# Regrouping the sample state updates of a hybrid decoder step and reordering the weight prefill of its even layer

## The chip, the cores and the metric

The kernel runs on one core of a Trainium2 chip. The metric is the device time of one execution in microseconds; three runs of the kernel before took 1033.07, 1034.30 and 1034.56 us.

## The reference, cut to what matters

Two decoder layers act on 256 prompt tokens and 32 sample tokens (8 sequences of 4). Layer 0 has attention and a gated DeltaNet with 4 heads; its state per sample sequence and head, 128 x 128, is an output. A mixture of 32 experts follows each mixer.

```python
def step(S, xs):                               # gated DeltaNet, one chunk
    w_v_c, w_k_c, qk_c, q_dec_c, k_dec_c, gl = xs
    v_new = w_v_c - jnp.einsum('nhcd,nhde->nhce', w_k_c, S)
    o = jnp.einsum('nhcd,nhde->nhce', q_dec_c, S) + jnp.einsum('nhij,nhje->nhie', qk_c, v_new)
    S = S * gl[..., None, None] + jnp.einsum('nhcd,nhce->nhde', k_dec_c, v_new)
    return S, o
...
out = jnp.einsum('nlc,cd->nld', mixed, w_out)  # even mixer: output projection
...
hg = jnp.einsum('nld,edf->nlef', h, w_gate)    # hierarchical MoE, 32 experts
hu = jnp.einsum('nld,edf->nlef', h, w_up)
act = jax.nn.silu(hg) * hu * gates.astype(h.dtype)[..., None]
return jnp.einsum('nlef,efd->nld', act, w_down)
```

## The kernel before

Weights of 1 MB each pass through a ring of 20 slots in SBUF; the even mixer uses slots 0 to 7 for its own weights and the rest as work space, so that the expert weights of the first mixture layer are prefilled as the work space falls free. Slots 8 and 9 hold the sample state S0, whose new value is stored to DRAM by one transfer of ScalarE's queue. Two experts' up weights have homes in old constants outside the ring, in nine tiles. All weight loads are issued in order by one queue (sync), which waits on semaphores between them. The eight state updates (one TensorE matmul into PSUM bank 6 or 7 and one VectorE addition each) lie between the pieces of the output projection. The expert turns take four experts at a time; the first turn does its gates, then its ups, for which it needs the homes, and frees ring slots for refills as it goes.

Of the kernel before, what the change touches and what calls it, by code (L numbers as in the profile page):

```python
# [7 lines left out]
ALU = mybir.AluOpType  # L8
# [14 lines left out]
HB, DB = 4, 128  # L23
# [20 lines left out]
MSLOTS, RSLOTS = 3 * QE, 20  # L44
# [30 lines left out]
def build(nc, t):  # L75

    ctx = ExitStack()
    with ctx:
# [3 lines left out]
        s = Named({n: ctx.enter_context(nc.semaphore(n)) for n in SEMS})  # L82
# [4 lines left out]
        ps = ctx.enter_context(nc.psum_tensor("ps", [P, 8, 512], F32))  # L87
# [65 lines left out]
        def wk(off, *dims):  # L153
# [6 lines left out]
            if len(dims) == 3:  # L160
# [30 lines left out]
        mixT = hT  # L191

        S0 = wk(0, NB * HB, P)
# [8 lines left out]
        vexp = wk(A, NB, P)  # L202
# [11 lines left out]
        k4, dq4 = wk(5632, P), wk(5760, TS)  # L214
# [34 lines left out]
        homes = [(cst[:, 512:1536], 4), (work[:, M + 384:M + 1408], 4), (lfp[:, :, :, :].rearrange("p a b c -> p (a b c)"), 2),  # L249
                 (cst[:, 0:256], 1), (neg2[:, :], 1), (wsm[:, :, :].rearrange("p k c -> p (k c)"), 1),  # L250
                 (lvl[:, :, :].rearrange("p a b -> p (a b)")[:, 608:864], 1),
                 (cs27[:, :, :].rearrange("p c w -> p (c w)")[:, 0:256], 1),
                 (wr[:, 0, :, :].rearrange("p k c -> p (k c)")[:, 0:256], 1)]
# [68 lines left out]
        def cview(u):  # L322
            return ring[:, u % SLOTS, :].rearrange("p (c d) -> p c d", c=2)
# [171 lines left out]
        def _(sp):  # L495
# [46 lines left out]
            def moe_load(layer, r, u, which=None):  # L542
                j = u % MSLOTS
                e = place_of(u, r)
                gates = [gate_no(r, u // MSLOTS, w) for w in range(QE)]
                m = WD if j >= 2 * QE else WG if u in gates else WU
                w = m[layer, e:e + 1] if which is None else m[layer, bass.ds(which, 1)]
                load(moe_slot(r, u), w.rearrange("e (p k) f -> p (e k f)", p=P))
# [29 lines left out]
                if j == 2 * QE or u == 0:  # L578
                    sp.wait_ge(s.dn_ps, past(layer, r, NQ, q))

            def homes_load(layer):
                for i, (tile_, n_pieces) in enumerate(homes):
                    if i == len(homes) - 1:
                        sp.wait_ge(s.rl_ps, 2 * layer + 1)
                    at = sum(n for _, n in homes[:i])
                    for e in range(at // KD, (at + n_pieces - 1) // KD + 1):
                        k0, k1 = max(at - KD * e, 0), min(at + n_pieces - KD * e, KD)
                        c0 = KD * e + k0 - at
                        sp.dma_start(tile_[:, DE * c0:DE * (c0 + k1 - k0)],
                                     WU[layer, e:e + 1].rearrange("e (p k) f -> p (e k f)", p=P)[:, DE * k0:DE * k1])\  # L590
                            .then_inc(s.up_home, 16)

            def fill_even():

                def over_weights(*us):
                    for u in us:
                        even_used(EVEN_UNITS - SLOTS + (u - EVEN_UNITS) % SLOTS)
                        moe_load(0, 0, in_slot[u][0][1])

                over_weights(2, 3, 4, 5)  # L600
                sp.wait_ge(s.dl_oss_ps, 1)
                sp.wait_ge(s.dl_vexp, NB)
                for u in (14, 15, 16, 17):
                    moe_load(0, 0, u)
                over_weights(6, 7, 0)
                sp.wait_ge(s.dl_su, 8)
                for u in (10, 11, 12, 13):
                    moe_load(0, 0, u)
                over_weights(1)
                sp.wait_ge(s.x_new, 3)  # L610
                sp.wait_ge(s.out_misc, 16 * 12)
                for u in range(18, RSLOTS):
                    moe_load(0, 0, u)
                sp.wait_ge(s.s0_stored, 16)
                for u in (8, 9):
                    moe_load(0, 0, u)
                homes_load(0)

            def fill_odd():

                def over_weights(*us):
                    for u in us:
                        odd_used(ODD_UNITS - SLOTS + u)
                        moe_load(1, 0, in_slot[u][0][1])

                sp.wait_ge(s.gm_sum, 6)
                for u in (14, 15):
                    moe_load(1, 0, u)
                over_weights(0)
                sp.wait_ge(s.gm_m, mix_no(NU - 1) + 1)  # L630
                for u in (11, 12, 13, 16):
                    moe_load(1, 0, u)
                sp.wait_ge(s.out_misc, 16 * 13)
                for u in (8, 9, 10):
                    moe_load(1, 0, u)
                over_weights(1, 2, 3)
                moe_load(1, 0, 17)
                over_weights(4, 5, 6, 7)
                sp.wait_ge(s.x_new, 9)
                for u in range(18, RSLOTS):  # L640
                    moe_load(1, 0, u)
                homes_load(1)

            def refill_quarter(layer, u, qr):
                q, j, e = u // MSLOTS, u % MSLOTS, place_of(u)
# [256 lines left out]
        def _(pe):  # L902
            mm = nc.tensor.matmul
# [29 lines left out]
            def out_proj(j, c):  # L933

                if c == 0:
                    wait_even(pe, 14 + j)
                w = cview(14 + j)
                for i in range(2):
                    for hf in range(2):
                        mm(ps[:, 2 * i + hf, :], mixT[:, 2 * j + c, P * i:P * (i + 1)],  # L940
                           w[:, c, 512 * hf:512 * (hf + 1)],
                           start=(j == 0 and c == 0), stop=False)
                if c == 1:
                    for e in range(2):
                        for qr in range(4):
                            last = mm(ps[TS * qr:TS * (qr + 1), 4, 0:QC], mixT[:, 2 * j + e, TP:T],
                                      w[:, e, QC * qr:QC * (qr + 1)],
                                      start=(j == 0 and e == 0), stop=False)
                    last.then_inc(s.w_used, 1)

            def out_last(lhs, w, c0, stop_sem):

                for e in range(2):
                    for qr in range(4):
                        last = mm(ps[TS * qr:TS * (qr + 1), 4, 0:QC], lhs[:, c0 + e, TP:T],
                                  w[:, e, QC * qr:QC * (qr + 1)], start=False, stop=e == 1)
                last.then_inc(stop_sem, 1)
                for b in range(4):
                    for e in range(2):
                        last = mm(ps[:, b, :], lhs[:, c0 + e, P * (b // 2):P * (b // 2 + 1)],  # L960
                                  w[:, e, 512 * (b % 2):512 * (b % 2 + 1)], start=False, stop=e == 1)
                    last.then_inc(stop_sem, 1)
# [430 lines left out]
            def broadcast(h):  # L1393
                mm(ps[:, (5, 6, 7, 5)[h], 0:T], norm_row(h), osr[:, :], start=True,
                   stop=True).then_inc(s.dl_oss_ps, 1)

            def state_change(j):
                q, h = j // HB, j % HB
                if j >= 2:
                    pe.wait_ge(s.dl_su, j - 1)  # L1400
                hs = slice(TS * h, TS * (h + 1))
                mm(ps[:, 6 + j % 2, :], k4[hs, :], vexp[hs, 4 * q:4 * q + 4, :], start=True,
                   stop=True).then_inc(s.dl_su_ps, 1)

            pe.wait_ge(s.dl_st_out, 1)
# [8 lines left out]
            out_proj(1, 1)  # L1414
            pe.wait_ge(s.dl_mixed, 3)
            broadcast(3)
            pe.wait_ge(s.dl_vexp, NB)
            state_change(0)
            state_change(1)
            pe.wait_ge(s.dl_mixed, HB)  # L1420
            out_proj(2, 0)
            state_change(2)
            state_change(3)
            out_proj(2, 1)
            for j in range(4, 8):
                state_change(j)
            wait_even(pe, 17)
            out_last(mixT, cview(17), 6, s.gm_o_ps)


            def moe(layer, n):
# [337 lines left out]
            for ev in V_ORDER:  # L1769
# [3 lines left out]
                elif ev != "s0":  # L1773
                    n, i = ev
# [97 lines left out]
        def _(act):  # L1872
# [223 lines left out]
            A_(osr[:, :], ps[:, 6, 0:T], ACT.Sqrt, scale=1.0 / DB, bias=epsb).then_inc(s.dl_rms, 1)  # L2096
            act.wait_ge(s.dl_st_out, 1)
            act.dma_start(t["delta_prompt"][0, 0].rearrange("h k v -> k h v"), Sp[:, 1]).then_inc(s.out_misc, 16)
            act.wait_ge(s.dl_su, 8)
            act.dma_start(t["delta_sample"][0].rearrange("b h k v -> k (b h) v"), S0[:, :, :]).then_inc(s.s0_stored, 16)  # L2100

            def moe(layer, n_):
                norm_stats(n_)
# [134 lines left out]
        def _(dve):  # L2238
# [352 lines left out]
            for j in range(8):  # L2591
                q, h = j // HB, j % HB
                dve.wait_ge(s.dl_su_ps, j + 1)
                V.tensor_tensor(S04[:, 4 * q:4 * q + 4, h, :], S04[:, 4 * q:4 * q + 4, h, :],
                                ps[:, 6 + j % 2, :].rearrange("p (b e) -> p b e", b=4), ALU.add).then_inc(s.dl_su, 1)

            def add_out(n):
                dve.wait_ge(s.gm_o_ps, 5 * n + 1)
# [387 lines left out]
```

## Time and profile before

| what | value |
|---|---|
| time of the profiled execution, its span | 1034.5 us, 1032.9 us |
| TensorE (PE) busy | 950.7 us, 92% |
| VectorE (DVE) busy | 431.9 us, 42% |
| ScalarE (ACT) busy | 229.2 us, 22% |
| moved by DMA | 293.15 MB, mean 284 GB/s |
| chain that ended last | PE 74%, DMA 12%, DVE 7% |
| of it the store of the sample state | 3% |

Busy shares are means over the span. The chain follows the last instruction back to whatever released each step. PE is the matmuls, PEld the weight loads into TensorE beside them; SPq and ACTq are the queues of sync and ScalarE that issue transfers.

### The profile page before, as it was taken

What the parts mean: (1) busy time and instruction counts of PE and PEld (TensorE: products, weight loads), DVE (VectorE), ACT (ScalarE), POOL (GpSimd) and SP (SyncE); (2) the same over time, 40 slices, a digit from 0 to 9 for tenths busy, and PEclk for the clock granted to TensorE, in tenths of its full rate; (3) what the DMA queues carried; (4) which work ended last, traced back from release to release, by engine and by line L of the source; (5) the groups of instructions that cost most, each with busy time, mean ns of one, the idle gap of its engine ahead of it and who ended that gap; (6) DMA issues with size and microseconds to landing.
All of it is one profiled execution on the core that took longest, in us unless ns stands there. A gap on an engine that the chain in (4) does not pass through costs nothing.

```text
span 1032.9 us, 18465 instructions
## 1 busy us (share of the span) xinstructions
PE 950.7 (92%) x6925; PEld 594.3 (58%) x6925; DVE 431.9 (42%) x1131; ACT 229.2 (22%) x497; POOL 88.6 (9%) x199
## 2 busy tenths in 40 slices
PE   8999989899989998998898799999999999987975
PEld 7777767676886365553443354578544755434622
DVE  3732555554855353543454220254102464433523
ACT  3321135544401041111110031230000421101102
POOL 6333232042000000000000000000000000000000
PEclk9999999999979999999999899999999999999998
DMA  9961167885902699999999995263694699999995
GB/s 286 250 190 44 44 222 237 290 307 201 349 2 98 236 339 388 415 421 419 418 421 418 368 347 163 93 211 114 247 404 133 233 371 405 420 418 420 420 411 179
DMA packets 98992, 293.15 MB, mean 284 GB/s; under 512 B 16972, under 2 KB 59004, under 8 KB 73519
## 3 DMA queue, kind: packets, MB, share of 16 engines
q1 hardware_dynamic: 84308, 267.64, 68.4%
q0 software_dynamic: 5152, 17.05, 5.2%
q10 hardware_dynamic: 9434, 7.19, 2.2%
q8 instruction: 58, 0.95, 0.4%
q14 instruction: 40, 0.32, 0.1%
HBM read 286.69 MB, written 5.16 MB: 283 GB/s over the span
## 4 chain that ended last, share of the span: by engine, by line
PE 74%; DMA 12%; DVE 7%; SPq 3%; ACT 2%; issue 2%; ACTq 0%; DVEq 0%
PE ps L1016 10%; PE ps L1486 7%; PE ps L1832 6%; PE ps L1500 6%; PE ps L1765 5%; DMA arena<-in_moe_w_up 5%; PE ps L1854 5%; PE ps L1556 3%; PE ps L1130 3%; DMA out_delta_sample<-arena 3%; PE ps L1614 3%; DMA arena<-in_moe_w_down 3%; PE ps L940 2%; PE ps L1143 2%; PE ps L1219 1%
## 5 line engine op out<-in xcount | busy, mean ns | idle before, releaser
L1016 PE MATMUL ps<-hT,arena 128*128 128x288 f32 x448 | 110.0, 407 | 0.0
L1500 PE MATMUL ps<-arena,hT 128*32 128x512 f32 x768 | 91.9, 634 | 14.3 <-DMA arena<-in_moe_w_up 10.2
L1486 PE MATMUL ps<-lvl,htok 128*128 128x128 f32 (+1 forms) x768 | 95.4, 281 | 6.4 <-DVE x L2746 6.4
L1486 PEld LDWEIGHTS ps<-lvl,htok 128*128 128x128 f32 x768 | 90.2, 191 | 16.7 <-issue 12.2
L1016 PEld LDWEIGHTS ps<-hT,arena 128*128 128x128 f32 x448 | 84.6, 190 | 23.5 <-issue 0.5
L1500 PEld LDWEIGHTS ps<-arena,hT 128*32 128x32 f32 x768 | 26.2, 116 | 74.4 <-issue 74.0
L1832 PE MATMUL ps<-arena 128*128 128x288 f32 x256 | 63.5, 406 | 0.0
L1765 PE MATMUL ps<-arena,hT 128*128 128x512 f32 x128 | 56.2, 595 | 0.0
L1832 PEld LDWEIGHTS ps<-arena 128*128 128x128 f32 x256 | 48.0, 190 | 13.0 <-issue 0.4
L2732 DVE TENSOR_SCALAR hT<-ps,nw 128x128 f32<-128x128 f32 (+1 forms) x64 | 22.7, 355 | 73.3 <-PE ps L1486 73.0
L1556 PE MATMUL ps<-arena,cst 128*32 128x512 f32 x448 | 51.0, 595 | 1.3 <-ACT cst L2137 1.3
L1854 PE MATMUL ps<-arena 128*128 128x512 f32 x112 | 49.8, 598 | 0.0
L2123 ACT ACTIVATE hT<-ps,nw 128x128 f32<-128x128 f32 (+1 forms) x64 | 23.7, 370 | 93.7 <-PE ps L1486 93.7
L881 POOL DMA_DIRECT2D arena<-in_cache_v x64 | 33.9, 529 | 84.2 <-PE ps L1219 36.0
L2132 ACT ACTIVATE wsm<-ps 128x256 f32<-128x256 f32 x16 | 6.2, 384 | 156.0 <-PE ps L1500 114.7
L1765 PEld LDWEIGHTS ps<-arena,hT 128*128 128x128 f32 x128 | 23.8, 190 | 28.2 <-issue 27.9
L859 POOL DMA_DIRECT2D lfp<-in_cache_logf x64 | 34.6, 540 | 61.4 <-issue 61.4
L1901 ACT ACTIVATE htok<-x 128x1024 f32<-128x1024 f32 (+1 forms) x15 | 15.7, 1047 | 100.3 <-PE ps L960 63.8
L2809 DVE TENSOR_TENSOR neg<-ps,wsm 128x256 f32<-128x256 f32 x16 | 6.8, 424 | 73.7 <-ACT wsm L2132 73.7
L2746 DVE TENSOR_TENSOR x<-x,ps 128x512 f32<-128x512 f32 x56 | 36.0, 684 | 2.7 <-PE ps L1614 2.3
L1520 PE MATMUL ps<-arena,hT 128*32 128x256 f32 x464 | 31.3, 383 | 6.0 <-DMA arena<-in_moe_w_up 6.0
L1854 PEld LDWEIGHTS ps<-arena 128*128 128x128 f32 x112 | 20.8, 190 | 26.0 <-issue 25.7
(534 smaller groups left out, 1391.4 us busy)
## 6 DMA issues: line engine op xcount, KB each, us to landing
arena<-in_moe_w_gate SPq DMA_DIRECT2D x64, 1024.0 KB, 16.9
arena<-in_moe_w_up SPq DMA_DIRECT2D x52, 1024.0 KB, 15.6
arena<-in_moe_w_down SPq DMA_DIRECT2D x48, 1024.0 KB, 19.0
arena<-in_cache_k SPq DMA_DIRECT2D x64, 256.0 KB, 3.9
arena<-in_cache_v POOLq DMA_DIRECT2D x64, 256.0 KB, 4.0
arena<-in_w_in_odd SPq DMA_DIRECT2D x16, 1024.0 KB, 10.9
arena<-in_w_in_even SPq DMA_DIRECT2D x14, 1024.0 KB, 9.1
arena<-in_moe_w_down SPq DMA_DIRECT2D x48, 256.0 KB, 7.5
```

The costliest lines, as they stand in the source:

```text
L859: pool.dma_start(lfp[:, grp, pg, bass.ds(bl * 8, 8)], cl[bass.ds(page, 1)].rearrange("a r h -> r (a h)")).then_inc(s.bias_pages, 16)
L881: pool.dma_start(vquad[gi:P:4, qd, bl].rearrange("p j c -> p (j c)"), cvp[bass.ds(page, 1)].rearrange("a (p j) h d -> (a p) (j h d)", j=4))\
L1016: last = mm(ps[:, c % 4, 0:T], w[:, k, P * (c % 2):P * (c % 2 + 1)], hT[:, k, :], start=k == 0, stop=k == KD - 1)
L1130: last = tr(ps[:, kt_bank(n), P * c:P * (c + 1)], kbuf[t % 4][:, n % 4, P * c:P * (c + 1)], ident[:, :])
L1486: last = mm(ps[:, row_bank(k), 0:w], htok[:, i, P * k:P * (k + 1)], pl[:, i, 0:w], start=i == 0, stop=i == 2)
L1500: last = mm(ps[EC * j:EC * (j + 1), q % 2, :], xgT[q % 2][:, k, EC * j:EC * (j + 1)], ring[:, sl:sl + 2, DE * k:DE * (k + 1)], start=k == ...
L1520: last = mm(ps[EC * j:EC * (j + 1), q % 2, DE * part:DE * (part + 1)], xgT[q % 2][:, k, EC * j:EC * (j + 1)], w, start=k == 0 and part == ...
L1556: last = mm(ps[EC * j:EC * (j + 1), 3 + hf, :], avT[:, f, EC * j:EC * (j + 1)], w[:, f, 512 * hf:512 * (hf + 1)], start=f == 0, stop=f == ...
L1765: last = mm(ps[:, bank, :], hT[:, k, P * i:P * (i + 1)], ring[:, oslot(2 * n):oslot(2 * n) + 2, QC * k:QC * (k + 1)], start=k == 0, stop=k ...
L1832: last = mm(ps[:, 5 + c % 2, 0:T], ring[:, oslot(8 + c // 2), QC * k + o:QC * k + o + P], hTn[:, k, :], start=k == 0, stop=k == KD - 1)
L1854: mm(ps[:, b, :], uT[:, c, P * (b // 2):P * (b // 2 + 1)], w[:, e, 512 * (b % 2):512 * (b % 2 + 1)], start=c == 0, stop=False)
L2746: V.tensor_tensor(xs, xs, ps[:, row_bank(j), :], ALU.add).then_inc(s.xadd, 1)
```

## The change

The state updates go through three PSUM banks (5, 6, 7) instead of two, in groups 0 to 2, 3 to 5 and 6 to 7. The last group stands inside the last output unit, between its sample rows and its prompt rows. The first output half of unit 2 comes ahead of the first group. The store of the sample state is cut into two halves; the first goes out after four updates, the second after eight and after the first has landed. In the sync queue, slots 18 and 19 and all homes but the last are now issued as soon as the mixed heads are complete, and slots 8 and 9 each wait for their half of the store.

```diff
-            def homes_load(layer):
-                for i, (tile_, n_pieces) in enumerate(homes):
-                    if i == len(homes) - 1:
-                        sp.wait_ge(s.rl_ps, 2 * layer + 1)
+            def homes_load(layer, which):
+                for i in which:
+                    tile_, n_pieces = homes[i]
...
-                over_weights(6, 7, 0)
+                over_weights(6, 7)
+                sp.wait_ge(s.dl_mixed, HB)
+                sp.wait_ge(s.out_misc, 16 * 12)
+                for u in range(18, RSLOTS):
+                    moe_load(0, 0, u)
+                homes_load(0, range(len(homes) - 1))
+                over_weights(0)
                 sp.wait_ge(s.dl_su, 8)
                 for u in (10, 11, 12, 13):
                     moe_load(0, 0, u)
+                sp.wait_ge(s.s0_stored, 16)
+                moe_load(0, 0, 8)
                 over_weights(1)
-                sp.wait_ge(s.x_new, 3)
-                sp.wait_ge(s.out_misc, 16 * 12)
-                for u in range(18, RSLOTS):
-                    moe_load(0, 0, u)
-                sp.wait_ge(s.s0_stored, 16)
-                for u in (8, 9):
-                    moe_load(0, 0, u)
-                homes_load(0)
+                sp.wait_ge(s.s0_stored, 32)
+                moe_load(0, 0, 9)
+                sp.wait_ge(s.rl_ps, 1)
+                homes_load(0, range(len(homes) - 1, len(homes)))
...
-                homes_load(1)
+                homes_load(1, range(len(homes)))
...
-            def out_last(lhs, w, c0, stop_sem):
+            def out_last(lhs, w, c0, stop_sem, between=()):
...
                 last.then_inc(stop_sem, 1)
+                for j in between:
+                    state_change(j)
                 for b in range(4):
...
-                if j >= 2:
-                    pe.wait_ge(s.dl_su, j - 1)
+                if j >= 3:
+                    pe.wait_ge(s.dl_su, j - 2)
                 hs = slice(TS * h, TS * (h + 1))
-                mm(ps[:, 6 + j % 2, :], k4[hs, :], vexp[hs, 4 * q:4 * q + 4, :], start=True,
+                mm(ps[:, 5 + j % 3, :], k4[hs, :], vexp[hs, 4 * q:4 * q + 4, :], start=True,
                    stop=True).then_inc(s.dl_su_ps, 1)
...
             broadcast(3)
+            out_proj(2, 0)
             pe.wait_ge(s.dl_vexp, NB)
-            state_change(0)
-            state_change(1)
             pe.wait_ge(s.dl_mixed, HB)
-            out_proj(2, 0)
-            state_change(2)
-            state_change(3)
+            for j in range(3):
+                state_change(j)
             out_proj(2, 1)
-            for j in range(4, 8):
+            for j in range(3, 6):
                 state_change(j)
             wait_even(pe, 17)
-            out_last(mixT, cview(17), 6, s.gm_o_ps)
+            out_last(mixT, cview(17), 6, s.gm_o_ps, (6, 7))
...
-            act.wait_ge(s.dl_su, 8)
-            act.dma_start(t["delta_sample"][0].rearrange("b h k v -> k (b h) v"), S0[:, :, :]).then_inc(s.s0_stored, 16)
+            for q in range(2):
+                act.wait_ge(s.dl_su, HB * (q + 1))
+                if q:
+                    act.wait_ge(s.s0_stored, 16)
+                act.dma_start(t["delta_sample"][0, 4 * q:4 * q + 4].rearrange("b h k v -> k (b h) v"),
+                              S0[:, 4 * HB * q:4 * HB * (q + 1), :]).then_inc(s.s0_stored, 16)
...
-                                ps[:, 6 + j % 2, :].rearrange("p (b e) -> p b e", b=4), ALU.add).then_inc(s.dl_su, 1)
+                                ps[:, 5 + j % 3, :].rearrange("p (b e) -> p b e", b=4), ALU.add).then_inc(s.dl_su, 1)
```

## Rows read from the trace of the kernel before

**Rows 1.** The chain that ended last: start us, duration us, what.

```profile
357.33 27.73 DMA out_delta_sample<-arena
...
390.21 9.20 DMA wr<-in_moe_w_up
```

**Rows 2.** TensorE's timeline: start us, us, operation, count [idle before, releaser].

```profile
352.95 1.13 PE L1402 MATMUL ps<-arena 32*128 32x512 f32 x4
...
354.85 1.72 PE L1402 MATMUL ps<-arena 32*128 32x512 f32 x4 [0.77 <-DVE arena L2594]
```

**Rows 3.** Stretches: length; busy PE, PEld, DVE, ACT, POOL; PE clock, DMA share, GB/s.

```profile
350.00:355.00 5.00, 4.23 (x26) 1.43 (x25) 0.89 (x2) 0.00 (x0) 0.00 (x0) 1.00 0.17 26
380.00:385.00 5.00, 5.00 (x30) 4.37 (x28) 2.60 (x12) 1.65 (x3) 0.00 (x0) 1.00 0.63 191
395.00:400.00 5.00, 1.44 (x32) 0.69 (x28) 4.13 (x26) 1.21 (x1) 0.00 (x0) 1.00 1.07 379
480.00:520.00 40.00, 31.74 (x239) 13.95 (x241) 15.52 (x38) 3.80 (x9) 0.00 (x0) 0.88 1.01 419
```

## The prediction

> What bounds the stretch is the chain around the sample state's store. The store of 2 MB starts when all eight state updates are added and takes 27.73 us, because weight loads run beside it; only then do the sync queue's last two state slots and the home pieces of the up weights go out, and the last piece takes 9.20 us to land [rows 1]. TensorE, which needs the homes for the second half of its first expert turn, stands still for 5.00 - 1.44 = 3.56 us in 395 to 400 us [rows 3]. From then on the first mixture layer lives on weight loads: in 480 to 520 us the DMA is full at 419 GB/s while TensorE is busy for only 31.74 of 40 us [rows 3].
>
> The change takes the homes and slots 18 and 19 out from behind the store and puts them into the gap in which the DMA moved only 26 GB/s, 350 to 355 us [rows 3]. Only slot 9 and one small home piece stay behind the second half of the store, and they have over 10 us to spare. So the 3.56 us wait goes. The groups of three also take away the waits between the last updates, 0.77 us ahead of the last four and 1.72 - 1.13 = 0.59 us among them [rows 2]; the two that move into the last unit are as much work as before. I count 1.4 us. Sum: 3.6 + 1.4 = 5.0 us.
>
> The refills of the ring follow TensorE's consumption, so the load stream also starts about 5 us earlier, and the later, load-bound turns keep the gain. The empty DMA time of 380 to 385 us (share 0.63 [rows 3]) can't give more, since refills wait for freed slots.
>
> The strongest way to slower: the two halves, one after the other among loads of larger packets, land after 395 us, so that slot 9, the last home and all refills behind them come some 5 us later than now and the kernel takes 1038 us.
>
> Predicted 1029.3 us, range 1026.5 to 1032.2; faster by over 0.2% 0.87, within 0.2% 0.09, slower 0.04.

## The result and the profile after

The change made the kernel slower, and its prediction was wrong.

| | before | after |
|---|---|---|
| median of 6 runs | 1033.68 us (1029.72 to 1034.84) | 1040.48 us (1037.39 to 1042.59) |
| ratio to before | | 1.0066, 95% interval 1.0045 to 1.0088 |
| profiled execution, its span | 1034.5, 1032.9 us | 1039.64, 1038.0 us |
| TensorE busy | 950.7 us, 92% | 946.6 us, 91% |
| VectorE, ScalarE busy | 431.9, 229.2 us | 431.3, 228.5 us |
| moved by DMA, mean | 293.15 MB, 284 GB/s | 293.15 MB, 282 GB/s |

No engine does more work than before. The time must have gone into waiting. The chain that ended last, after, in the stretch that [rows 1] showed of before (start us, duration us, what):

```profile
350.07 1.11 PE ps L1407 x6
351.18 0.68 DVE arena L2601
351.86 0.02 issue
351.88 20.55 DMA out_delta_sample<-arena
372.43 0.02 issue
372.45 0.02 ACTq L2105
372.47 0.04 issue
372.51 0.40 ACTq L2106
372.91 0.05 issue
372.95 0.12 ACT htok L1904
373.08 0.84 issue
373.92 1.22 ACT htok L1904 x3
375.14 0.30 ACT hT L1892
375.44 0.04 issue
375.48 1.18 PE ps L1447 x2
```

The store is still on the chain, but what it releases is another. Before, it released the sync queue (the last home follows at 390.21 us, [rows 1]). Now it releases ScalarE: L2105 is the new wait for the first half, L2106 issues the second half, and only then come ScalarE's own L1904 (the norm's sums) and L1892 (its copy of hT), for which TensorE's router matmul L1447 waits. TensorE's waits between 350 and 410 us, after (who waited for what: total us, times, longest us):

```profile
PE ps L1447 <- ACT hT L1892: 12.3, 1, 12.3
PE ps L1451 <- ACT arena L2112: 0.5, 1, 0.5
```

The wait for the homes, which stood at the end of the same phase before, is gone from this list, as forecast. It was:

```profile
PE ps L1520 <- DMA wr<-in_moe_w_up: 3.6, 1, 3.6
```

ScalarE's side of it, first before and then after (timeline: start us, us, what, count, idle before it and what ended that):

```profile
360.24 1.06 ACT L1901 ACTIVATE htok<-x 32x1024 f32<-32x1024 f32 x1 [31.86 <-DVE x L2601]
```

```profile
351.88 21.02 ACTq L2106 DMA_DIRECT2D out_delta_sample<-arena  x2
372.95 1.05 ACT L1904 ACTIVATE htok<-x 32x1024 f32<-32x1024 f32 x1 [46.27 <-DMA out_delta_sample<-arena]
```

Three of the stretches of [rows 3], and four more (length; busy PE, PEld, DVE, ACT, POOL; PE clock, DMA share, GB/s), after:

```profile
350.00:355.00 5.00, 5.00 (x34) 2.04 (x31) 3.64 (x7) 0.00 (x0) 0.00 (x0) 1.00 0.99 338
...
365.00:370.00 5.00, 0.00 (x0) 0.00 (x0) 0.00 (x0) 0.00 (x0) 0.00 (x0) 0.51 1.03 392
370.00:375.00 5.00, 0.00 (x0) 0.00 (x0) 0.00 (x0) 2.05 (x4) 0.00 (x0) 0.50 0.50 122
375.00:380.00 5.00, 4.52 (x16) 2.38 (x17) 0.46 (x1) 2.17 (x7) 0.00 (x0) 0.63 1.00 382
...
390.00:395.00 5.00, 5.00 (x34) 4.53 (x34) 3.68 (x18) 0.06 (x1) 0.00 (x0) 1.00 0.00 0
395.00:400.00 5.00, 5.00 (x53) 3.29 (x51) 0.77 (x3) 0.73 (x2) 0.00 (x0) 1.00 0.22 70
...
480.00:520.00 40.00, 33.87 (x264) 17.81 (x263) 11.88 (x29) 4.90 (x12) 0.00 (x0) 0.91 1.01 419
```

The gap of 350 to 355 us is filled (338 GB/s against 26) and TensorE works through 395 to 400 us. But in 365 to 375 us no compute engine does anything before ScalarE resumes, and in 390 to 395 us the DMA, its prefill done, is empty, since the refills wait for an expert turn that starts late: the first gather begins at 393.55 us, against 385.14 before.

TensorE's updates, after, for [rows 2]:

```profile
344.31 1.14 PE L1407 MATMUL ps<-arena 32*128 32x512 f32 x6
...
350.00 1.13 PE L1407 MATMUL ps<-arena 32*128 32x512 f32 x6
```

Three updates (six rows of the trace) take the 1.13 us that two took before.

### The profile page after: what moved, and what is told of

The parts are those of the page before. It is cut to its first block, busy times and chain, and to the rows that moved or that the text cites. A ratio compares the mean times of both kernels' runs of the same rounds, so it can differ in the third digit from the quotient of the medians.

```text
span 1038.0 us, 18467 instructions
## 1 busy us (share of the span) xinstructions
PE 946.6 (91%) x6925; PEld 589.9 (57%) x6925; DVE 431.3 (42%) x1131; ACT 228.5 (22%) x497; POOL 88.8 (9%) x199
## 2 busy tenths in 40 slices
DMA packets 99007, 293.15 MB, mean 282 GB/s; under 512 B 16987, under 2 KB 59019, under 8 KB 73534
## 4 chain that ended last, share of the span: by engine, by line
PE 75%; DMA 10%; DVE 7%; SPq 3%; ACT 2%; issue 2%; ACTq 0%; DVEq 0%
PE ps L1021 10%; PE ps L1489 8%; PE ps L1835 6%; PE ps L1503 6%; PE ps L1768 5%; DMA arena<-in_moe_w_up 5%; PE ps L1857 5%; PE ps L1559 3%; PE ps L1135 3%; PE ps L1617 3%; DMA arena<-in_moe_w_down 2%; PE ps L943 2%; DMA out_delta_sample<-arena 2%; PE ps L1148 2%; PE ps L934 2%
## 5 line engine op out<-in xcount | busy, mean ns | idle before, releaser
L1489 PEld LDWEIGHTS ps<-lvl,htok 128*128 128x128 f32 x768 | 90.3, 192 | 16.7 <-issue 12.3
L1904 ACT ACTIVATE htok<-x 128x1024 f32<-128x1024 f32 (+1 forms) x15 | 15.7, 1045 | 113.6 <-PE ps L965 63.8
L1768 PEld LDWEIGHTS ps<-arena,hT 128*128 128x128 f32 x128 | 23.9, 190 | 28.2 <-issue 27.9
```

The source lines that it names most:

```text
L1489: last = mm(ps[:, row_bank(k), 0:w], htok[:, i, P * k:P * (k + 1)], pl[:, i, 0:w], start=i == 0, stop=i == 2)
L1768: last = mm(ps[:, bank, :], hT[:, k, P * i:P * (i + 1)], ring[:, oslot(2 * n):oslot(2 * n) + 2, QC * k:QC * (k + 1)], start=k == 0, stop=k ...
```

## The experiments

Every time is a median with the ratio to before from runs on the same chip. The last two experiments ran on another chip than the first four, so across them the ratios compare better than the times. Traces are counted from each run's own start, and the same work can lie some us apart in two of them. Where it matters, times are given from the first output half, the first matmuls of the output projection, which start at 323.49 us before, at 321.79 us after and at 328.35 us with the store in one piece.

### The second half on a semaphore of its own: no wait of ScalarE's program

The kernel after, with:

```diff
-                if q:
-                    act.wait_ge(s.s0_stored, 16)
...
-                              S0[:, 4 * HB * q:4 * HB * (q + 1), :]).then_inc(s.s0_stored, 16)
+                              S0[:, 4 * HB * q:4 * HB * (q + 1), :]).then_inc((s.s0_stored, s.s1_stored)[q], 16)
...
-                sp.wait_ge(s.s0_stored, 32)
+                sp.wait_ge(s.s1_stored, 16)
```

> The kernel after, with the second half of the store counted by a semaphore of its own, so that ScalarE need not wait for the first half to land before it issues the second. Theory W (ScalarE stands in that wait from about 352 to 372 us and the norm's sums and the copies behind it come late): both halves go out within 4 us of each other, TensorE's 12.3 us wait on ScalarE's copy of hT goes, the first gather starts 8 us earlier than before the change's first gather minus nothing, near 380 us, and the time is 1026 to 1031 us, 9 to 14 us less than with the wait. Rival L (the halves land late whatever ScalarE does, and slot 9, the last home and the refills behind them set the time): the gather starts early too, but TensorE then stands in the first expert turn for the homes or the refills, and the time stays at 1035 us or more.

Measured: 1034.88 us, ratio 1.0014 (1.0000 to 1.0028). Between the two theories: 5.6 us better than after, yet no faster than before. The chain that ended last, of this kernel:

```profile
355.03 1.30 DVE arena L2599 x2
356.33 0.02 issue
356.35 12.86 ACTq L2104
369.21 0.05 issue
369.25 0.12 ACT htok L1904
```

The wait on the semaphore is gone, and ScalarE is held all the same: the issue of the second half takes 12.86 us, where that of the first, or of the whole store before, takes 0.40 to 0.43 us. TensorE's wait on ScalarE's copy was 6.8 us:

```profile
PE ps L1447 <- ACT hT L1892: 6.8, 1, 6.8
```

So the wait in the program was gone, but not the hold on ScalarE, and both theories missed. The theory had to be put wider: whatever holds ScalarE between the halves costs its length. The issue ended at 369.21 us, 5.0 us before the first half had landed (issue at 353.69 us, 20.5 us to landing).

### The halves alone, in the kernel before

The kernel before, with the two halves and the wait between them, and the sync queue waiting for both (32) where it waited for the one store:

```diff
-            act.wait_ge(s.dl_su, 8)
-            act.dma_start(t["delta_sample"][0].rearrange("b h k v -> k (b h) v"), S0[:, :, :]).then_inc(s.s0_stored, 16)
+            for q in range(2):
+                act.wait_ge(s.dl_su, HB * (q + 1))
+                if q:
+                    act.wait_ge(s.s0_stored, 16)
...
-                sp.wait_ge(s.s0_stored, 16)
+                sp.wait_ge(s.s0_stored, 32)
```

> The kernel before with the store alone changed: two halves, ScalarE waiting for the first to land; order of the loads and groups of updates as before. Theory W says that the wait is long only because the loads issued ahead of and beside the first half take the DMA: here the DMA is nearly empty from 346 to 357 us, the first half goes out near 350 us and lands in 4 to 9 us, ScalarE is free by 360 us when its first work arrives, and the time is within 3 us of before (1031 to 1037). Rival H (the wait or the cutting of the store costs by itself): the first half takes 15 us or more to land here too and the kernel is 5 us or more slower than before.

Measured: 1032.76 us, ratio 0.9997 (0.9977 to 1.0016): no difference. ScalarE's timeline, and the store's transfers from issue to landing:

```profile
347.39 8.02 ACTq L2103 DMA_DIRECT2D out_delta_sample<-arena  x2
357.86 1.05 ACT L1901 ACTIVATE htok<-x 32x1024 f32<-32x1024 f32 x1 [31.82 <-DVE x L2605]
```

```profile
DMA to landing us min/median/max: 5.3/15.0/24.6
```

Here the first half is out at 347.39 us and lands 5.3 us later. The wait is over before the updates that the second half needs are added, and ScalarE starts its sums at 357.86 us, when VectorE's addition (L2605) releases it, not a DMA. Neither the wait nor the cutting of the store costs anything here, and Rival H falls. While the first half was on its way the weight loads moved only 0.13 MB. Two things differ in the changed kernel, and no run separates them: the loads that were brought forward are still landing when the first half goes out, and in groups of three the fourth update, and with it the first half, comes 3.8 us later (30.1 us from the first output half, 26.3 here), so that the loads released by the last update follow it after 2.7 us instead of 7.6.

### The store in one piece again

The kernel after, with ScalarE's one store after eight updates put back, and slots 8 and 9 both behind it:

```diff
-            for q in range(2):
-                act.wait_ge(s.dl_su, HB * (q + 1))
...
+            act.wait_ge(s.dl_su, 8)
+            act.dma_start(t["delta_sample"][0].rearrange("b h k v -> k (b h) v"), S0[:, :, :]).then_inc(s.s0_stored, 16)
...
-                sp.wait_ge(s.s0_stored, 32)
+                sp.wait_ge(s.s0_stored, 16)
```

> The kernel after with the store in one piece again, issued after all eight updates; slots 8 and 9 both wait for it. Theory W: ScalarE is free at about 355 us, its wait is gone in another way than with a second semaphore, and the time is 1026 to 1032 us, within 3 us of that run. Rival L: the store lands as late as the halves or later (374 us and after), both slots, the last home and the refills come behind it, and the time is 1035 us or more.

Measured: 1028.21 us, ratio 0.9948 (0.9930 to 0.9966), 12.3 us under after. ScalarE's timeline and the sync queue's late loads in this kernel:

```profile
361.11 0.43 ACTq L2103 DMA_DIRECT2D out_delta_sample<-arena  x1
362.72 1.05 ACT L1904 ACTIVATE htok<-x 32x1024 f32<-32x1024 f32 x1 [29.48 <-DVE x L2604]
```

```profile
382.39 0.33 SPq L513 DMA_DIRECT2D arena<-in_moe_w_down  x1
382.77 0.43 SPq L513 DMA_DIRECT2D arena<-in_moe_w_gate  x1
383.24 0.43 SPq L513 DMA_DIRECT2D arena<-in_moe_w_down  x1
383.72 0.67 SPq L588 DMA_DIRECT2D wr<-in_moe_w_up  x1
```

The store lands 21.3 us after its issue, and slots 8 and 9 and the last home go out behind it at 382 to 384 us. From the first output half, slots 8 and 9 go out at 54.0 and 54.9 us here and at 50.7 and 61.5 us in the kernel after. In the run with a semaphore of its own both went out earlier than here (50.6 and 53.7 us), and that kernel was 6.7 us slower. TensorE waited for no DMA between 350 and 440 us in the kernel after. So the rival that late slots set the time falls. They are not quite free, though:

```profile
389.66 0.64 PE L1523 MATMUL ps<-arena,hT 128*32 128x256 f32 x8 [1.30 <-issue]
```

The view names no releaser for this stop, but the line waits for all four gates of the first turn, and one of them, in slot 1, now stands in the sync queue behind slot 8 and so behind the store. It went out at 382.77 us and took 6.8 us to land, until 389.57 us.

### The groups alone

The kernel before, with the three banks, the groups of three and the last group inside the last unit; store and order of the loads as before.

```diff
-                if j >= 2:
-                    pe.wait_ge(s.dl_su, j - 1)
+                if j >= 3:
+                    pe.wait_ge(s.dl_su, j - 2)
...
-            out_last(mixT, cview(17), 6, s.gm_o_ps)
+            out_last(mixT, cview(17), 6, s.gm_o_ps, (6, 7))
```

> The kernel before with the updates in groups of three on three banks alone; store and order of the loads as before. The traces show TensorE from the sample rows of the fourth half unit to the router's first transposes in 21.3 us with the change and 25.2 us without: theory W expects this 3.9 us gain here too, the store going out about 3 us earlier, and as the store, the homes and the wait behind them still set the first turn, a time 1 to 4 us under before (1030 to 1033). Rival G (the new grouping itself costs, for instance by later sample rows): same as before or slower.

Measured: 1033.33 us, ratio 0.9989 (0.9972 to 1.0006): the same as before, just outside the forecast 1030 to 1033. The 3.9 us are there (from the first output half to the router's transposes 38.7 us, 42.6 before), but the store goes out only 1.1 us earlier on that scale, not 3, and TensorE gives the rest back in front of the homes:

```profile
PE ps L1520 <- DMA wr<-in_moe_w_up: 6.4, 1, 6.4
```

That wait was 3.6 us before. A gain of TensorE's ahead of a store that sets the end of the stretch turned into a longer wait.

### The second half issued by GpSimd

The kernel with the semaphore of its own, ScalarE issuing the first half only, and GpSimd, idle by then, the second in two transfers:

```diff
+            pool.wait_ge(s.dl_su, 2 * HB)
+            for b in (4, 6):
+                pool.dma_start(t["delta_sample"][0, b:b + 2].rearrange("b h k v -> k (b h) v"),
+                               S0[:, HB * b:HB * (b + 2), :]).then_inc(s.s1_stored, 16)
...
-                sp.wait_ge(s.s1_stored, 16)
+                sp.wait_ge(s.s1_stored, 32)
```

> The kernel after, but ScalarE issues only the first half of the store; GpSimd, which has nothing left to do in this layer, issues the second half (as two transfers) after all eight updates. With a semaphore of its own for the second half ScalarE was still held, from 356 to 369 us, by issuing the second transfer itself. Theory W (whatever holds ScalarE there costs its length, the halves as such cost nothing): ScalarE starts the norm's sums within 2 us of the sample rows' addition, TensorE's wait on its copy of hT is under 1 us, and the time is 1026 to 1031 us, like the run with the store in one piece (1028.2). Rival L (two halves beside the early loads cost by landing late, slots 8 and 9 with them): TensorE's wait on hT is gone all the same and the time stays at 1033 us or more.

Measured: 1027.22 us, ratio 0.9948 (0.9911 to 0.9985). ScalarE's timeline:

```profile
355.46 0.40 ACTq L2107 DMA_DIRECT2D out_delta_sample<-arena  x1
359.74 1.05 ACT L1908 ACTIVATE htok<-x 32x1024 f32<-32x1024 f32 x1 [29.48 <-DVE x L2609]
```

The first half takes 23.9 us to land here, longer than in any other run, and slots 8 and 9 go out at 379.43 and 380.28 us. With ScalarE out of the way the kernel is as fast as with one store (ratio 0.9948 both times). So the hold on ScalarE is what the halves cost in the changed kernel; nothing beyond it stands clear of the noise.

### The order of the loads alone

The kernel before with the new order in the sync queue, the store in one piece, updates in pairs:

```diff
-                over_weights(6, 7, 0)
+                over_weights(6, 7)
+                sp.wait_ge(s.dl_mixed, HB)
...
+                homes_load(0, range(len(homes) - 1))
+                over_weights(0)
```

> The kernel before with the new order of the loads alone (the store in one piece, updates in pairs on two banks). The gain of the store-in-one-piece kernel over before, 5.2 us, is put down here to the loads taken out from behind the store (3.6 us of TensorE's wait for the homes) and to the regrouping (3.9 us earlier in the trace, of which nothing arrived when it was made alone, since the store and the homes behind it still set the first turn). Theory W: 1029 to 1032 us, TensorE's wait for the homes gone, the rest of the gain missing. Rival (the order gives all of it and the regrouping nothing): 1028 us or less. Rival (the early loads only crowd the store): 1033 us or more.

Measured: 1031.82 us, ratio 0.9987 (0.9963 to 1.0010). The time lies in the range of theory W and the wait for the homes is gone from the trace, but the interval holds 1, no change, so how much the order gives alone stays open. What is measured is that groups and order without the hold on ScalarE give 0.5% together.

## Why the prediction was wrong

**The main cause.** The change has ScalarE issue the sample state's store in two halves and wait, in its own program, until the first has landed. Next in ScalarE's program stand the mixture layer's norm and half of the copies of hT that the router's matmuls read, and the trace shows ScalarE starting on them only when the wait and the second issue are over. The first half took 20.55 us to land, until 372.43 us; ScalarE started its sums at 372.95 us instead of 360.24 us (51.2 us after the first matmuls of the output projection, 36.8 before the change), TensorE stood 12.3 us in front of the copy of hT, and the kernel took 1040.5 us instead of 1033.7. The size of the hold sets the time: with TensorE's wait on that copy at 12.3, 6.8 and 0 us the kernel took 1040.5, 1034.9 and 1028.2 us. The first is the change as it is. In the second ScalarE's program no longer waits for the first half, but issuing the second half still held it for 12.86 us. The third is the whole change with the store put back into one piece. With the halves kept and the second issued by GpSimd, on another chip, the kernel took 1027.2 us, and the last two of these runs have the same ratio to before, 0.9948.

**The step that failed** was the reading of the store's second half: that only a weight slot and one small home piece stood behind it, with over 10 us to spare. This looked for what waits for the store in the sync queue alone, and put the new wait of ScalarE at nothing without a reason. The line that issues the store stands in ScalarE's program, and the new wait was in the diff; the prediction does not ask what comes behind it in that program. What came behind it cost TensorE 12.3 us. The chain of before could not show it, since there the issue took 0.43 us and ScalarE went on.

**The forecast way to slower was another one.** It had the halves land after 395 us and the slots, the last home and the refills come late behind them, for 1038 us. The time is near that, by another way: the halves landed at 372.4 and 383.3 us, and TensorE waited for no DMA between 350 and 440 us. A kernel in which the two slots of the state were reloaded earlier (50.6 and 53.7 us from the first matmuls of the output projection, the one without ScalarE's wait for the first half) took 1034.9 us, and one in which they were reloaded later (54.0 and 54.9 us, with the store in one piece) took 1028.2 us.

**Neither the wait nor the new order of the loads is slow alone.** With the halves and the wait put into the old kernel the first half landed in 5.3 us and the time was that of before, ratio 0.9997 (0.9977 to 1.0016). With the new order alone the ratio was 0.9987 (0.9963 to 1.0010). The two halves need company to be slow. In the old kernel the weight loads moved 0.13 MB while the first half of 1.05 MB was on its way; in the changed one they moved 6.54 MB in 352 to 372 us, and 5.3 us become 20.55. The loads that were brought forward had landed by 357.0 us, so they make up only the first 5 us of this. The rest is beside five loads of 1 MB that the kernel before issues too, and which the half now meets: they queue behind the new ones, and in groups of three the half goes out 3.8 us later and only 2.7 us ahead of the last four, where it had 7.6 us in the old kernel. How the delay divides between the order and the grouping no run shows.

The DMA view of the changed kernel for 359.5 to 367 us shows how the half was served (queue: packets, MB, share of 16 engines; q1 carries the weight loads, q10 the store):

```profile
q1 hardware_dynamic: 404, 2.93, 92.5%
q10 hardware_dynamic: 404, 0.21, 9.1%
```

Both queues moved the same number of packets, but a packet of the store is a run of 512 bytes and one of a load is some 14 times as large. The Trainium skill, "DMA: Bandwidth & Descriptors", section "Queues, rings and completion order", says that a DMA engine goes round the queues that have work, a packet at a time; the trace agrees, with 404 packets against 404. The load order was meant to use the empty gap; the small store needed that gap too.

**What was right, and one term that was mis-sized.** The wait for the homes (3.6 us) did go. The regrouping was put at 1.4 us of TensorE and measured 3.9 (25.2 to 21.3 us from the fourth half unit's sample rows to the router's transposes): three updates in a group take the 1.1 us that two took, and the granted clock, which dipped to 0.66 in 355 to 360 us before, stayed at 1.00, so that the last unit's sample matmuls took 1.07 us instead of 1.94 and its prompt ones 7.13 instead of 7.88. But made alone the regrouping gave nothing (ratio 0.9989, 0.9972 to 1.0006): TensorE's wait for the homes grew from 3.6 to 6.4 us. The sum, 5 us faster, is what the change gives when ScalarE isn't held: 1028.2 us, ratio 0.9948 (0.9930 to 0.9966). In part that is luck: the regrouping gives more than the sum says, and something is lost that the sum lacks. The change also puts one gate of the first expert turn behind the store in the sync queue, and with the store in one piece TensorE stood 1.3 us before its first gate matmul, until that load had landed (389.57 us; the matmul starts at 389.66). How the 0.5% divides between order and groups the runs do not settle.

**The rest of the loss.** From the first matmuls of the output projection, the first gather of the expert turn comes 14.0 us later than with the store in one piece (71.8 against 57.8 us), and TensorE's wait explains 12.3 of them. While it waited, the granted clock fell to 0.50, the 1.2 GHz level; it was 0.63 in the 5 us after, and two router matmuls took 1.18 us where four take 1.16 at full clock. Most of the rest is lost there.

## What to carry to other kernels

When a diff adds a wait, read on in the program of the engine that waits, not only in the queue that the wait is about: here ScalarE was held with everything behind the wait, and TensorE with it. Both remedies that were tried worked: an engine that has nothing left to do issues the second half, or the store stays one transfer. And when loads are moved into a gap of the DMA, look for the small transfer that was quick because of that gap, and for who waits for it.

## What the runs showed of the hardware

- A second transfer on the same queue can hold the issuing engine without any semaphore: its issue took 12.86 us while the first half (1 MB in runs of 512 bytes) was on its way, against 0.40 us for the first and 0.43 us for all 2 MB at once. Where the first half had landed, the second took 0.40 to 0.43 us as well. The hold ended 5.0 us before the first half landed, when 862 of the 2064 packets of one half had moved. GpSimd's second quarter was issued 9.45 us after its first, which took 8.9 us to land; its queue is of another kind (software_dynamic in the trace, where ScalarE's is hardware_dynamic), and whether the same holds it up is not shown. What limit is reached was not tried. The Trainium skill, "DMA: Bandwidth & Descriptors", section "Issuing engines are not separate DMA queues", says that issuing from several engines saves only the time to initiate a transfer, which is usually small beside the transfer. Here that time was 12.86 us, for a transfer that landed 20.9 us after its issue began, and with the other engine the ratio to before went from 1.0014 to 0.9948 (1034.9 to 1027.2 us, on two chips), so the measurement decides.
- The same 1 MB store took 5.3, 20.55 and 23.9 us to land, by what else the DMA carried. Beside loads it moved one packet for each packet of theirs (404 to 404 in 7.5 us), and so 0.21 MB against 2.93.
- Three matmuls of 32 rows each, on three bands of rows and three banks, took 1.14 us where two took 1.13.
